# Expert results added to the residual by VectorE from PSUM instead of copies on two engines and GpSimd additions

### What does this kernel compute?

```python
def moe_swiglu(h, router_w, exp_w_gate_up, exp_w_down):
    logits = (h @ router_w).astype(jnp.float32)
    top_v, top_i = lax.top_k(logits, TOP_K)
    gates = jax.nn.softmax(top_v, axis=-1)
    combine = jnp.sum(jax.nn.one_hot(top_i, N_EXPERTS, dtype=jnp.float32) * gates[..., None], axis=-2)
    y = jnp.zeros(h.shape, jnp.float32)
    for e in range(N_EXPERTS):
        y = y + combine[..., e:e + 1] * swiglu(h, exp_w_gate_up[e], exp_w_down[e], D_FF_EXPERT).astype(jnp.float32)
    return y.astype(h.dtype)
...
            x = x + moe_swiglu(h, router_w[j], exp_w_gate_up[j], exp_w_down[j])
    return rms_norm(x, final_norm)
```

### What was edited?

ScalarE's and VectorE's scaled copies, the four `expert_y` buffers, their two semaphores and GpSimd's loop are taken out. VectorE multiplies each block in PSUM by its gate and adds it to `x` in one operation, four an expert, in the place in its order where its two copies stood. TensorE's wait before the `pick` transposes is now for all four additions of the expert before.

```diff
-            pool.wait_ge(routed, 1)
-            rounds = pool.value_load(rounds_i[0:1, 0:1], min_val=1, max_val=ROUNDS)
-            with pool.Fori(0, pool.snap(rounds * NE - 1)) as t:
-                for h in range(2):
-                    for b in range(TB):
-                        i = 2 * h + b
-                        pool.wait_ge(y_weighted_act if b == 0 else y_weighted_dve, t * 2 + (h + 2))
-                        xo = x[:, b, h * 512:(h + 1) * 512]
-                        pool.tensor_tensor(xo, y_scaled[i][:], xo, ALU.add).then_inc(x_added, 1)
...
                 expert_gate_up(1, U_EXP, steps)
-                pe.wait_ge(y_weighted_act, t * 2 + 1)
-                pe.wait_ge(y_weighted_dve, t * 2 + 1)
+                pe.wait_ge(x_added, t * 4 + 4)
...
-                    act.wait_ge(x_added, t * 4 + 4)
-                    act.wait_ge(gate_ready, t + 1)
-                    for h in range(2):
-                        act.wait_ge(scattered, t * 4 + (2 * h + 5))
-                        A(y_scaled[2 * h][:], bank[(6, 5)[h]][:], ACT.Copy,
-                          scale=gate_now[:, 0:1]).then_inc(y_weighted_act, 1)
...
-                    dve.wait_ge(x_added, t * 4 + 4)
                     for h in range(2):
-                        dve.wait_ge(scattered, t * 4 + (2 * h + 6))
-                        V.tensor_scalar(y_scaled[2 * h + 1][:], bank[(7, 2)[h]][:], gate_now[:, 1:2],
-                                        None, MUL).then_inc(y_weighted_dve, 1)
+                        for b in range(TB):
+                            dve.wait_ge(scattered, t * 4 + (2 * h + b + 5))
+                            xo = x[:, b, h * 512:(h + 1) * 512]
+                            V.scalar_tensor_tensor(xo, bank[(6, 7, 5, 2)[2 * h + b]][:], gate_now[:, b:b + 1], xo,
+                                                   MUL, ADD).then_inc(x_added, 1)
```

More of the change, by code:

```diff
@@ L181, in build @@
         ffn_gain = sb_at("expert_gain", [P, D], F32, E0 + 14336)
-        y_scaled = [sb_at(f"expert_y{i}", [P, 512], F32, E0 + 18432 + 2048 * i) for i in range(2 * TB)]
         e_silu = sb_at("expert_silu", [P, E_STEP], F32, E0 + 10240)
@@ L246, in build @@
         scattered, x_added, x_final = sem("scattered"), sem("x_added"), sem("x_final")
-        y_weighted_act, y_weighted_dve = sem("y_weighted_act"), sem("y_weighted_dve")
         def tiles(ap, k0, nk, c0, w):
@@ L1725, in output_lo @@
                                 y_s[0][:, h * 512:(h + 1) * 512].bitcast(F32), SUB).then_inc(e_y_lo, 1)
-            V.sem_inc(y_weighted_act, 1)
-            V.sem_inc(y_weighted_dve, 1)
             V.sem_inc(x_added, 4)
```

### What does the profiler show before the change?

How to read it: one execution, slowest core, us unless ns; L and a number is a source line. 1 busy time by engine, 2 the same in 40 slices (tenths; PEclk the granted TensorE clock), 3 DMA queues, 4 the chain that set the end, 5 groups by cost and what they waited for, 6 DMA issues and landing times.

```text
span 1471.7 us, 21342 instructions
## 1 busy us (share of the span) xinstructions
PE 1428.5 (97%) x7345; PEld 1201.4 (82%) x7345; DVE 1176.4 (80%) x1280; ACT 984.6 (67%) x1241; POOL 61.3 (4%) x57
## 2 busy tenths in 40 slices
PE   6999999999998999999999999999999999999997
PEld 5886799998867888888888888888888888888885
DVE  5655644454667899999899899989989989998996
ACT  6455643344555777777777777777777777777774
POOL 2000000000000000200200020020010002001000
PEclk9999999999999999999999999999999999999999
DMA  8450455555413999899899999989989999998993
GB/s 291 159 187 29 144 173 196 173 191 160 164 44 115 373 376 374 310 376 375 315 368 372 337 347 373 375 316 369 374 320 365 376 332 352 375 371 319 365 375 142
DMA packets 190858, 421.11 MB, mean 286 GB/s; under 512 B 6656, under 2 KB 33360, under 8 KB 190832
## 3 DMA queue, kind: packets, MB, share of 16 engines
q1 hardware_dynamic: 190336, 419.55, 78.9%
q10 hardware_dynamic: 288, 1.05, 0.2%
q0 software_dynamic: 208, 0.16, 0.1%
HBM read 419.68 MB, written 1.05 MB: 286 GB/s over the span
## 4 chain that ended last, share of the span: by engine, by line
PE 82%; DVE 8%; issue 5%; ACT 2%; DMA 2%; DVEq 0%; SPq 0%; ACTq 0%
PE bank L430 25%; PE bank L432 25%; PE bank L431 25%; DVE weights_lo L1272 4%; PE bank L833 2%; PE bank L812 1%; DMA weights_raw<-in_exp_w_gate_up 1%; DMA weights_raw<-in_w_in_a 1%; ACT weights_hi L898 1%; ACT swa_scores L1147 0%; DVE expert_y L1783 0%; ACT mem_probs L970 0%; PE bank L450 0%; DVE hT_lo L1718 0%; DVE swa_scores L1569 0%
## 5 line engine op out<-in xcount | busy, mean ns | idle before, releaser
L1272 DVE TENSOR_TENSOR weights_lo<-weights_raw,weights_hi 128x1024 fp32r<-128x1024 f32 (+1 forms) x796 | 955.1, 1247 | 115.7 <-ACT weights_hi L898 112.4
L898 ACT ACTIVATE weights_hi<-weights_raw 128x1024 fp32r<-128x1024 f32 (+1 forms) x796 | 794.2, 1052 | 233.0 <-DMA weights_raw<-in_exp_w_gate_up 118.7
L430 PE MATMUL bank<-weights_hi,hT_hi 128*128 128x512 f32 (+2 forms) x1472 | 578.6, 393 | 11.3 <-DVE weights_lo L1272 5.4
L432 PE MATMUL bank<-weights_lo,hT_hi 128*128 128x512 f32 (+2 forms) x1472 | 571.8, 388 | 0.0
L431 PE MATMUL bank<-weights_hi,hT_lo 128*128 128x512 f32 (+2 forms) x1472 | 570.8, 388 | 0.0
L430 PEld LDWEIGHTS bank<-weights_hi,hT_hi 128*128 128x128 f32 x1472 | 277.2, 188 | 69.6 <-issue 7.9
L432 PEld LDWEIGHTS bank<-weights_lo,hT_hi 128*128 128x128 f32 x1472 | 277.0, 188 | 57.8
L431 PEld LDWEIGHTS bank<-weights_hi,hT_lo 128*128 128x128 f32 x1472 | 277.4, 188 | 54.6
L430 PE MATMUL bank<-hT_hi,weights_hi 128*128 128x256 f32 x384 | 109.2, 284 | 0.6 <-DVE hT_lo L1310 0.6
L432 PE MATMUL bank<-hT_lo,weights_hi 128*128 128x256 f32 x384 | 108.6, 283 | 0.0
L431 PE MATMUL bank<-hT_hi,weights_lo 128*128 128x256 f32 x384 | 108.6, 283 | 0.0
(11 more groups left out here) (268 smaller groups left out, 974.9 us busy)
## 6 DMA issues: line engine op xcount, KB each, us to landing
weights_raw<-in_exp_w_gate_up SPq DMA_DIRECT2D x224, 1024.0 KB, 5.1
weights_raw<-in_exp_w_down SPq DMA_DIRECT2D x112, 1024.0 KB, 4.8
weights_raw<-in_ffn_w_gate_up SPq DMA_DIRECT2D x22, 1024.0 KB, 5.0
weights_raw<-in_ffn_w_down SPq DMA_DIRECT2D x11, 1024.0 KB, 4.7
weights_raw<-in_w_in_a SPq DMA_DIRECT2D x9, 1024.0 KB, 6.6
weights_raw<-in_w_out SPq DMA_DIRECT2D x8, 1024.0 KB, 4.8
weights_raw<-in_w_in_b SPq DMA_DIRECT2D x6, 1024.0 KB, 5.0
weights_raw<-in_w_mem_kv SPq DMA_DIRECT2D x4, 1024.0 KB, 10.8
```

Source lines behind the costliest of these rows:

```text
L430: mm(psum, st[0], mv[0], start=first, stop=False)
L432: return mm(psum, st[0], mv[1], start=False, stop=last)
L898: A(whi[n % RING][:, half], raw[n % RING][:, half], ACT.Copy).then_inc(weights_hi, 1)
L1272: ins = V.tensor_tensor(wlo[n % RING][:, half], raw[n % RING][:, half], whi[n % RING][:, half].bitcast(F32), SUB)
```

### What were the times without the change?

| | |
|---|---|
| median of 3 runs | 1476.41 us (1472.98 to 1477.3) |
| profiled execution, its own time | 1473.47 us |
| its span | 1471.7 us |
| PE busy | 1428.5 us (97%) |
| VectorE busy | 1176.4 us (80%) |
| ScalarE busy | 984.6 us (67%) |
| GpSimd busy | 61.3 us (4%), 52.6 us of it the 28 additions of L420 |
| DMA | 421.11 MB, mean 286 GB/s |

### What happened to the run time?

Change in run time: -0.37%.

| | before | after |
|---|---|---|
| median, 6 runs each | 1476.21 us (1472.98 to 1477.3) | 1470.65 us (1468.49 to 1472.47) |
| ratio, 95% interval | | 0.9963, [0.9953, 0.9973] |
| profiled execution, its own time; span | 1473.47; 1471.7 us | 1472.47; 1470.7 us |
| VectorE busy | 1176.4 us | 1164.0 us |
| weight splits on VectorE, mean of one | 1247 ns | 1217 ns |

The account below looks back on a forecast made before the run. TensorE was taken to bound the expert stage; 1476.4 us less 2.5 for the `hT_lo` waits plus 1.0 for the pick transposes gave 1474.9, taken as 1474.6 for a possible little extra saving, range 1471.0 to 1478.0.

Parts of the forecast that it names:

- TensorE sets the pace, and VectorE holds it up only at the boundaries: Expert stage: matmuls follow each other; TensorE's waits on `hT_lo` total 4.0 us, about 2.5 us at the seven boundaries.
- The additions cost VectorE at least 2.7 us an expert, and the four new operations 1.6 us: VectorE between experts: GpSimd's additions cost about 1.0 us before and 1.7 us after scaling; VectorE gets ahead about 1.1 us.
- The wait for `hT_lo` is 0.36 us an expert, 2.5 us in all, and VectorE can hardly give back more: TensorE at the seven boundaries: VectorE's lead removes the 0.36 us wait at each, 2.5 us gained.
- The pick transposes wait 0.1 to 0.2 us for the additions, about 1 us in all: TensorE at each boundary: counter-term, additions end near 1350.8 us, transposes reached at 1350.72 us; about 1 us lost.
- ScalarE's copies don't matter: ScalarE at the boundaries: it loses two copies but waits for weights anyway; no gain counted.
- The way to the slower side (the splits before the scaling don't speed up): Boundaries: additions end 1.0 us later, TensorE stands 1.2 us each, saving only 0.36; 1482 us. Slower by over 0.3%: chance 0.10.

### Why was the prediction wrong?

The measured time, 1470.65 us, is 5.6 us below before. The forecast was 1474.6 us in a range from 1471.0 to 1478.0, most likely no difference over 0.3%. The mechanism was right, and two sizes in the sum were wrong, both to the side of too little gain. The main cause of the gain: GpSimd's additions no longer make VectorE's weight splits wait, so the low part of the down operand, `hT_lo`, reaches TensorE in time at each of the seven boundaries between experts. This accounts for 4.5 of the 5.6 us. The period of an expert went from 124.04 to 123.39 us; with only GpSimd's additions left out of the kernel before it is the same 123.39 us (1471.73 us in all), and with useless additions put back on GpSimd in the changed kernel it is 125.75 us (1487.62 us).

- *TensorE sets the pace, and VectorE holds it up only at the boundaries.* Right. In the kernel before with only GpSimd's additions left out VectorE is a further 0.6 us ahead, and the period is the same 123.39 us.
- *The additions cost VectorE at least 2.7 us an expert, and the four new operations 1.6 us.* Right in kind; 3.36 and 1.32 us were measured. VectorE is ahead by 2.05 us instead of about 1.1.
- *The wait for `hT_lo` is 0.36 us an expert, 2.5 us in all, and VectorE can hardly give back more.* This is the step that failed. The booked wait was taken for the loss. TensorE starts a matmul every 0.23 us, but each is recorded with 0.39 us, and idle time is counted from the recorded end. The matmul that waited started 0.72 to 0.75 us after the one ahead of it, the next one after 0.33: 0.59 to 0.62 us lost at a wait booked with 0.33 to 0.36. The period changed by 0.65 us, which over seven boundaries gives 4.5 us instead of 2.5. The Trainium skill says in "Perfetto Trace Analysis", section "Tensor Engine Instruction (MATMUL, LD_WEIGHTS)", that the profiler estimates the end of a TensorE instruction and doesn't observe it; the records here, 0.39 us long and 0.23 us apart, agree.
- *The pick transposes wait 0.1 to 0.2 us for the additions, about 1 us in all.* Wrong: there was no wait. From the first scatter matmul to the transposes it is 7.30 us both before and after. The splits had been added up from the duration of a pair and the additions from that of a single one, but the records of operations one behind the other overlap by some 0.1 us: four splits take 4.62 us and not 4.72, four additions 2.72 and not 3.0. The additions ended 0.35 us before TensorE came. With each of VectorE's additions made twice (1491.57 us), three of seven intervals grew by 2.34 to 2.41 us, which is 2.72 less that room.
- *ScalarE's copies don't matter.* Right: with them kept in the changed kernel it took 1471.33 us.
- *The way to the slower side (the splits before the scaling don't speed up).* It did not come about: these four went from 5.72 to 4.62 us. With the useless additions on GpSimd they took 5.73 us; VectorE's additions then ended 1.1 us later, and the transposes came 0.8 us late, where the prediction had 1.2 us.

With both sizes set right the sum is 1476.2 - 4.5 = 1471.7 us. That is still inside the stated range; the measured median lies 0.35 us below the range, and the 1 us between it and this sum is not explained. The 4.5 us lie within the interval of the comparison, 4.0 to 6.9 us, so no run tells the rest from chance; both kernels' runs spread over some 4 us. The two other kernels with the same period, the changed one with ScalarE's copies kept and the one before with only GpSimd's additions left out, lie 5.0 and 4.6 us below the runs of the kernel before that were taken with them.

### What carries over to other kernels?

An engine that looks idle and cheap may be paid for by its neighbour: when GpSimd works on SBUF beside VectorE operations with two SBUF inputs, look at the durations of those operations while it runs, not only at waits. To price a stall of TensorE, take the distances between the starts of the matmuls around it, also the first one behind it, less the usual distance, and not the idle time in the profile. And when work is moved in front of something another engine waits for, add up chains from the joint durations of such rows in the timeline: here 0.35 us of room at the `pick` transposes decided between no cost and a new wait.

### What did the runs show of the hardware?

- GpSimd and VectorE took strict turns when both read two operands from SBUF (the kernel before, last boundary): a split of 1.22 us took 2.32 us, an addition of 1.28 us 2.29 us, and the ends came by turns 1.08 to 1.16 us apart. A VectorE operation with one operand in PSUM ran in 0.67 us beside an addition, 0.68 without.
- Behind the matmul that had waited for `hT_lo`, TensorE's next one started after 0.33 us instead of 0.23 us, and the one after that again after 0.23 us. It was 0.31 us behind the `pick` transposes too, where TensorE hadn't waited (changed kernel, 1350.48 us).
- With VectorE's additions made twice TensorE stopped at each of the seven boundaries with 2.18 us booked. After three of these stops the granted clock was lower (0.66, 0.66 and 0.70 over 5 us), after four it was full.
- One late weight load cost a whole interval 1.05 us in the profiled run of the changed kernel: ScalarE waited 1.78 us for it near 1070 us, and TensorE then for `hT_lo` (0.77 us booked). The delay wasn't caught up within the interval.
